# Constant products in the idle time of TensorE, and half of a key update moved to VectorE, in a two-layer hybrid model

**Profile.** The page is one execution under the profiler, slowest core; times in us unless marked ns, Lnnn a source line. Parts: engine busy times, 40 slices in busy tenths (PEclk is TensorE's granted clock), DMA queues, the critical chain, the costliest instruction groups (busy, mean ns, idle before and its releaser), DMA issues. The chain is left out here.

```text
span 4737.4 us, 54617 instructions
## 1 busy us (share of the span) xinstructions
PE 4108.7 (87%) x22108; PEld 2973.3 (63%) x22108; DVE 1524.6 (32%) x3095; ACT 1020.1 (22%) x2083; POOL 596.7 (13%) x712
## 2 busy tenths in 40 slices
PE   8999568779988689999997999558589985999998
PEld 3467568646654489999997468548356643444444
DVE  1011666655551411111111101656555524111111
ACT  2100221146661001111111200131366610000000
POOL 0000326420000000001110000336300000000000
PEclk9999655689999889999999999655799997999999
DMA  6433000000004357777774200000000033789896
GB/s 204 134 125 122 3 2 1 13 0 1 1 1 156 129 177 254 254 245 252 240 240 154 68 18 24 2 2 1 13 1 1 1 143 129 263 313 323 308 316 209
DMA packets 306014, 573.49 MB, mean 121 GB/s; under 512 B 27970, under 2 KB 62946, under 8 KB 304818
## 3 DMA queue, kind: packets, MB, share of 16 engines
q1 hardware_dynamic: 295092, 533.38, 32.0%
q0 software_dynamic: 10752, 37.75, 3.6%
HBM read 533.27 MB, written 37.83 MB: 121 GB/s over the span
## 5 line engine op out<-in xcount | busy, mean ns | idle before, releaser
L2088 PE MATMUL ps<-arena 128*128 128x160 f32 x4096 | 560.9, 300 | 3.6 <-DVE arena L2181 3.6
L2088 PEld LDWEIGHTS ps<-arena 128*128 128x128 f32 x4096 | 558.6, 190 | 4.0 <-issue 3.8
L2124 PE MATMUL ps<-arena 128*128 128x512 f32 x1024 | 444.4, 595 | 2.9 <-DVE arena L2181 2.9
L544 PE MATMUL ps<-arena 128*128 128x256 f32 (+3 forms) x1856 | 384.0, 368 | 0.0
L1632 PE MATMUL ps<-arena 96*128 96x512 f32 (+1 forms) x800 | 336.6, 557 | 50.4 <-ACT arena L1382 48.0
L544 PEld LDWEIGHTS ps<-arena 128*128 128x128 f32 x1856 | 332.4, 191 | 63.1 <-issue 20.9
L2124 PEld LDWEIGHTS ps<-arena 128*128 128x128 f32 x1024 | 195.3, 191 | 249.1 <-issue 249.1
L1382 ACT ACTIVATE arena<-ps,small 128x512 f32<-128x512 f32 (+1 forms) x400 | 275.9, 696 | 317.0 <-DVE small L1551 301.7
L488 PE MATMUL ps<-arena 128*128 128x512 f32 (+1 forms) x896 | 336.6, 535 | 1.8 <-DMA arena<-in_w_in 1.8
L1235 PE MATMUL ps<-arena 64*128 64x64 f32 (+1 forms) x2160 | 225.0, 401 | 124.2 <-POOL arena L1003 97.4
L1235 PEld LDWEIGHTS ps<-arena 64*128 64x128 f32 x2160 | 220.0, 313 | 129.4 <-issue 105.9
(11 more groups left out here) (335 smaller groups left out, 4566.0 us busy)
## 6 DMA issues: line engine op xcount, KB each, us to landing
arena<-in_ex_w_gate SPq DMA_DIRECT2D x64, 2048.0 KB, 8.0
arena<-in_ex_w_up SPq DMA_DIRECT2D x64, 2048.0 KB, 13.0
arena<-in_ex_w_down SPq DMA_DIRECT2D x64, 2048.0 KB, 10.0
arena<-in_ada_w SPq DMA_DIRECT2D x42, 1024.0 KB, 7.1
arena<-in_w_in SPq DMA_DIRECT2D x20, 512.0 KB, 4.9
xnd<-arena SPq DMA_DIRECT2D x18, 512.0 KB, 2.8
arena<-in_w_out SPq DMA_DIRECT2D x4, 2048.0 KB, 10.4
arena<-in_ada_w SPq DMA_DIRECT2D x3, 2048.0 KB, 8.2
```

Of the source, the lines that this page charges most:

```text
L544: mm = e.matmul(ps[:, 4 + m % nb, c0:c1], hT[:, k, j * P:(j + 1) * P], tview(n)[:, k, c0:c1], start=k == 0, stop=k == KD - 1)
L2088: mm = e.matmul(ps[:, 3 + f % 3, 256 * n:256 * n + tw], w[:, k, f * P:(f + 1) * P], XT[:, k, 0:tw], start=k == 0, stop=k == KD - 1)
L2124: mm = e.matmul(ps[:, 2 + 2 * h + n, :], XT[:, k, 0:P], w[:, k, 512 * h:512 * h + 512], start=k == 0, stop=k == KD - 1)
```

**Timings so far.**

- time, median of 3: 4746.21 us (4740.34 to 4747.44)
- time of the profiled execution: 4739.24 us
- its span: 4737.4 us
- mean granted TensorE clock: 0.888
- busy PE / VectorE (DVE) / ScalarE (ACT) / GpSimd (POOL): 87% / 32% / 22% / 13%

**Computes.**

```python
def _mlstm_out(state, chunk):
    ...
    s = jnp.einsum('bhtd,bhsd->bhts', q, k) * w_tok
    num = jnp.einsum('bhts,bhsv->bhtv', s, v) + w_st[..., None] * jnp.einsum('bhtk,bhkv->bhtv', q, c_mat)
    den = s.sum(axis=-1) + w_st * jnp.einsum('bhtk,bhk->bht', q, n_vec)
    return num / jnp.maximum(jnp.abs(den), jnp.exp(-m_t))[..., None]

def _hgrn_out(s_mat, chunk):
    q, k, v, log_f = chunk
    ...
    b = jnp.cumsum(log_f, axis=-2)
    dec = jnp.exp(jnp.where(seen, b[..., :, None, :] - b[..., None, :, :], -jnp.inf))
    a = jnp.einsum('bhtk,bhsk,bhtsk->bhts', q, k, dec)
    return jnp.einsum('bhts,bhsv->bhtv', a, v) + jnp.einsum('bhtk,bhkv->bhtv', q * jnp.exp(b), s_mat)
```

**Patch.** A helper `dense` multiplies two constant matrices, `ones` and the 512 columns of constants that start at `flip`, into a PSUM bank whose content nothing reads afterwards; nothing in the results depends on it. It is called at waits of TensorE in `mlstm` and `hgrn`, once before every Gram matrix from the third on, and once for every tile's outputs. Beside this, for every second group of `hgrn` (odd g) VectorE multiplies the keys by their decay, where GpSimd did it, and the semaphore counts follow.

```diff
--- before.py
+++ after.py
@@ -122,6 +122,12 @@
             return cst[:, CC[name][0]:CC[name][0] + CC[name][1]]
 
         ident, ones = K("ident"), K("ones")
+
+        def dense(e, bank, n, w=512):
+
+            c0 = CC["flip"][0]
+            for _ in range(n):
+                e.matmul(ps[:, bank, 0:w], ones, cst[:, c0:c0 + w], start=True, stop=True, skip_group_check=True)
 
         ended = sem("stage_ended")
         const_in = sem("const_in")
@@ -828,14 +834,17 @@
                 hn[2](e, l + 1)
 
             def pe(e):
+                dense(e, 7, 7)
                 e.wait_ge(S("ml_step"), 10 * l + 2)
                 for d in range(2):
                     e.matmul(ps[:, 0, 40 * d:40 * d + 40], K("ge" if d else "le"), LF[:, 40 * d:40 * d + 40], start=True, stop=True)
                 e.matmul(ps[0:1, 0, 128:208], ones[:, 0:1], LF, start=True, stop=True).then_inc(S("ml_p"), 1)
+                dense(e, 7, 12)
                 e.wait_ge(S("ml_step"), 10 * l + 3)
                 for d in range(2):
                     mm = e.matmul(ps[0:40, 1, P * d:P * d + P], GG[:, 40 * d:40 * d + 40], K("flip") if d else ident, start=True, stop=True)
                 mm.then_inc(S("ml_p"), 1)
+                dense(e, 7, 3)
                 e.wait_ge(S("ml_step"), 10 * l + 5)
                 for d in range(2):
                     mm = e.matmul(ps[0:1, 2, 40 * d:40 * d + 40], CM[:, d, P - 1:P], ident[0:40, 0:40], start=True, stop=True)
@@ -861,6 +870,7 @@
                 e.matmul(ps[0:40, 5, 0:P], CR, K("flip"), start=True, stop=True)
                 e.matmul(ps[:, 5, 128:168], K("flip"), CR, start=True, stop=True).then_inc(S("ml_p"), 1)
                 e.wait_ge(S("ml_kto"), NJ * (l + 1))
+                dense(e, 7, 2)
                 for i in range(steps):
                     e.wait_ge(S("ml_vw"), 2 * (l * steps + i + 1))
                     if i >= 2:
@@ -872,6 +882,7 @@
                             mm = e.matmul(ps[:, 2 * (i % 2) + d, 130 * x:130 * x + 130], KT[:, ORDER[d][i], x * P:(x + 1) * P],
                                           VW[i % 2][:, d, 2 * x:2 * x + 2, :], start=True, stop=True)
                     mm.then_inc(S("ml_u"), 1)
+                    dense(e, 7, 1, 256)
                 e.wait_ge(S("ml_cs"), 4 * steps * (l + 1))
 
                 def values(m, j):
@@ -891,6 +902,7 @@
                 for m, j in enumerate(range(jo, NJ)):
                     if m:
                         e.wait_ge(S("ml_e"), ob + m)
+                    dense(e, 2, 1, 256)
                     for d in range(2):
                         i = ORDER[d].index(j)
                         for h in range(H):
@@ -947,6 +959,8 @@
             made = [(g, k) for g, k in items if groups[g][0] >= jo]
             moved = [(g, k) for g, k in items if k]
             g0, m0, p0 = ((0, 0, 0), (len(hg_items(0)), len([x for x in hg_items(0) if x[1]]), len(HG_GROUPS[0])))[l]
+            w0 = len([x for x in hg_items(0) if x[1] and x[0] % 2 == 0]) * l
+            u0 = 2 * m0 - w0
             ob, tb = (0, NJ)[l], NJ * l
             last = {g: items.index((g, len(LEVELS))) for g in range(len(groups))}
             preps = [g for g, _ in items if _ <= 1]
@@ -968,6 +982,21 @@
             def done(g, k):
                 return m0 + moved.index((g, k)) + 1
 
+            def shared(g, k):
+
+                return k > 0 and g % 2 == 1
+
+            def u_no(g, k):
+                return u0 + sum(1 + shared(*x) for x in moved[:moved.index((g, k)) + 1])
+
+            def w_no(g, k):
+                return w0 + sum(not shared(*x) for x in moved[:moved.index((g, k)) + 1])
+
+            def updated(e, g, k):
+                e.wait_ge(S("hg_u"), u_no(g, k))
+                if not shared(g, k):
+                    e.wait_ge(S("hg_w"), w_no(g, k))
+
             def prep_no(g):
                 return p0 + preps.index(g) + 1
 
@@ -1007,17 +1036,18 @@
                 for g, k in items:
                     if k:
                         w = gate(k)
-                        if (g, k) in made:
+                        if (g, k) in made and not shared(g, k):
                             e.wait_ge(S("hg_g"), g0 + made.index((g, k)) + 1)
                         if k == 1:
                             e.wait_ge(S("hg_q1"), backward_no(g))
                         else:
                             e.wait_ge(S("hg_t"), done(g, k - 1))
-                            e.wait_ge(S("hg_w"), done(g, k - 1))
-                        o, _ = halves(KA[:, :, span(g)], w)
-                        e.tensor_tensor(o, o, decay(g, w, 1), ALU.mult).then_inc(S("hg_w"), 1)
-                        e.wait_ge(S("hg_u"), done(g, k))
-                        e.wait_ge(S("hg_w"), done(g, k))
+                            if not shared(g, k):
+                                e.wait_ge(S("hg_w"), w_no(g, k - 1))
+                        if not shared(g, k):
+                            o, _ = halves(KA[:, :, span(g)], w)
+                            e.tensor_tensor(o, o, decay(g, w, 1), ALU.mult).then_inc(S("hg_w"), 1)
+                        updated(e, g, k)
                         t = F[:, :, span(g)].rearrange("p x (b s m) -> p x b s m", s=2, m=w)
                         e.tensor_tensor(t[:, :, :, 0, 0], t[:, :, :, 0, 0], t[:, :, :, 1, 0], ALU.mult).then_inc(S("hg_t"), 1)
                     if (g, k) in ready:
@@ -1129,9 +1159,14 @@
                         e.wait_ge(S("hg_q0"), prep_no(g))
                     else:
                         e.wait_ge(S("hg_t"), done(g, k - 1))
-                        e.wait_ge(S("hg_u"), done(g, k - 1))
+                        e.wait_ge(S("hg_u"), u_no(g, k - 1))
                     _, o = halves(QA[:, :, span(g)], w)
                     e.tensor_tensor(o, o, decay(g, w, 0), ALU.mult).then_inc(S("hg_u"), 1)
+                    if shared(g, k):
+                        if k == 1:
+                            e.wait_ge(S("hg_q1"), backward_no(g))
+                        o, _ = halves(KA[:, :, span(g)], w)
+                        e.tensor_tensor(o, o, decay(g, w, 1), ALU.mult).then_inc(S("hg_u"), 1)
 
                 def merge(g, k):
                     m = g0 + made.index((g, k))
@@ -1211,13 +1246,13 @@
                     m = g0 + made.index((g, k))
                     if m >= g0 + 2:
                         e.wait_ge(S("hg_m"), m - 1)
+                        dense(e, 2 * (m % 2), 1)
                     if k == 0:
                         e.wait_ge(S("hg_q1"), backward_no(g))
                     elif k == 1:
                         e.wait_ge(S("hg_q0"), prep_no(g))
                     else:
-                        e.wait_ge(S("hg_u"), done(g, k - 1))
-                        e.wait_ge(S("hg_w"), done(g, k - 1))
+                        updated(e, g, k - 1)
                     for i, j in enumerate(tiles(g)):
                         tok = slice(j * P, (j + 1) * P)
                         for a_ in range(2):
@@ -1236,8 +1271,7 @@
                     mm.then_inc(S("hg_g"), 1)
 
                 def turned(g):
-                    e.wait_ge(S("hg_u"), done(g, len(LEVELS)))
-                    e.wait_ge(S("hg_w"), done(g, len(LEVELS)))
+                    updated(e, g, len(LEVELS))
                     for j in tiles(g):
                         n = tile_no(j)
                         if n > tb + 2:
@@ -1258,6 +1292,8 @@
                             mm = e.matmul(ps[:, 6 + n % 2, x * P:(x + 1) * P], (KA if x < 2 else QA)[:, x, j * P:(j + 1) * P], v, start=True, stop=True)
                         mm.then_inc(S("hg_um"), 1)
 
+                e.wait_ge(S("hg_ln"), 4 * l + 1)
+                dense(e, 0, 8)
                 for n, (g, k) in enumerate(items):
                     if (g, k) in made:
                         gram(g, k)
@@ -1277,6 +1313,7 @@
                 def tokens(m, j):
                     if m >= 8:
                         e.wait_ge(S("hg_y"), ob + m - 7)
+                    dense(e, m % 8, 1, 256)
                     for h in range(H):
                         mm = e.matmul(ps[:, m % 8, 64 * h:64 * h + 64], A[:, h % 2, j, h // 2, :], TM[:, j, TM_HI + 64 * h:TM_HI + 64 * h + 64],
                                       start=h == 0, stop=False, skip_group_check=True)
```

**Forecast.** It took TensorE at half clock as the bound, VectorE coming near once the clock rose. Gains of 30 us (first layer), 20 us (second) and 15 us (mLSTM outputs) sum to -65 us: 4681 us, range 4620 to 4755 us.

**After the run.** The kernel now needs 1.1% more time.

| | before | changed |
|---|---|---|
| time, median | 4746.82 us | 4791.89 us |
| ratio (95% interval) | | 1.0111 (1.0066 to 1.0157) |
| span of the profiled execution | 4737.4 us | 4788.1 us |
| mean granted TensorE clock | 0.888 | 0.907 |

What follows compares the result with a forecast made beforehand.

Steps and rivals of the forecast that it cites:

- TensorE sets the pace of the Gram stretches at half clock, and VectorE and GpSimd wait for it: Among the Gram matrices: TensorE busy 19.96 of 20 us at clock 0.50, 106 ns a record, VectorE and GpSimd mostly waiting.
- At full clock the Gram records of an item halve, from 3.4 to 1.7 us, and the product costs 0.87 us: First layer's Gram items: 1,200 records fall from 127 to 64 us; added products cost 0.87 us each, 40 us.
- The 240 records of transposes and states of the first layer give back some 17 us: First layer's Gram stage: transposes and states also speed up, some 17 us more, for net about -40 us.
- The clock will not be full all the time, so count -30 us in place of -40: First layer's Gram stage: net gain of about 40 us discounted to 30 us for time below full clock.
- The -30 and -20 us of the forecast: Gram stages: gains counted as 30 us in the first layer and 20 us in the second.
- The clock can rise inside this stage, as where state products over all 128 rows are mixed in, and the constant products will raise it: Gram stage: clock was 0.82 from 780 to 800 us with state products, so constant products were expected to lift it.
- The rival of the forecast: Clock stays 0.50, 76 products cost 1.74 us each, nothing given back: +130 us or more, 4880 us; slower given 0.13.
- The forecast's "about 4770 us" for half of this effect: Whole kernel: the time given if half of the rival's +130 us effect came about; slower given 0.13.
- Products ahead of a stage fall into idle time: Products ahead of the stages cost nothing, as PE was busy only 1.40 of 20 us at 500 us.
- The mLSTM's outputs gain 15 us: mLSTM outputs: 18 small products cost 8 to 15 us, PE's 10 us a tile halves; about -15 us net.
- GpSimd would limit the Gram items at full clock, so half of its keys' updates have to go: Gram items: GpSimd's 1.65 us keys' update would have limited; with the move, VectorE takes 2.6 us on average.

**Why the prediction was wrong.**

The kernel became 1.1% slower, 4791.89 us against 4746.82 us, where 1.4% faster was forecast. The main cause: the 76 constant products of 512 columns that stand ahead of the Gram matrices are work in line on the engine that sets the pace, and the clock that they buy is not held for long enough to pay for them. Without them, all else kept, the kernel took 4751.66 us: 40 of the 45 us. With them and the move of the keys' updates, and no other product, it took 4778.86 us (ratio to before 1.0066, 1.0050 to 1.0083), against 4748.40 us with the move alone (1.0009, 1.0000 to 1.0019). Half clock means here a granted clock of 0.50 (1.2 GHz), the Gram stretch is what lies between the first and the last Gram product of a layer, and an item is one group at one level.

- *TensorE sets the pace of the Gram stretches at half clock, and VectorE and GpSimd wait for it.* Right. An item of two tiles took 3.41 us at half clock, and moving half of the keys' updates from GpSimd to VectorE, with no product anywhere, left the time where it was (4748.40 us).
- *At full clock the Gram records of an item halve, from 3.4 to 1.7 us, and the product costs 0.87 us.* Both a little short: the whole item took 2.99 us, not 2.57. From one start to the next the 32 Gram records took 1.93 us at full clock and the product 1.06 us. What full clock gives back is then 0.42 us an item, half of the 0.84 us that the forecast implied.
- *The 240 records of transposes and states of the first layer give back some 17 us.* The first layer has 120 such records; 240 is the number of both layers. And at least half of the 80 state records already ran at full clock before the change, when their median was 275 ns, the same as after it.
- *The clock will not be full all the time, so count -30 us in place of -40.* This is the step that failed. The discount took a part of the gain away, but at half clock an item does not gain nothing, it loses: 5.61 us against 3.41, five times what one at full clock gains. Of the two-tile items 84% would have had to run at full clock to break even; 21 of 28 did in the first layer (75%) and 14 of 28 in the second (50%). The mean clock of the two Gram stretches was 0.87 and 0.68. Items of one tile took 2.09 us at full clock with their product against 1.71 us at half clock without one, a loss at either clock. The -30 and -20 us of the forecast came out as +8.7 and +19.8 us. The layer with the lower clock lost more, as this demands.
- *The clock can rise inside this stage, as where state products over all 128 rows are mixed in, and the constant products will raise it.* The first half is right, the second is not what happened. After a wait of 1.16 us for VectorE the clock fell to 0.50 and stayed there from 751 to 784 us with TensorE busy 31.46 of 33 us and a constant product in every item. In the second layer it was 0.50 for the first 95 us of the Gram stretch, with TensorE busy 87.93 us of them. In both layers it rose only behind the first full-height transposes of the keys, at 786 and 3286 us. The Trainium skill, page "TensorE: Matmul & The Clock Gate", Part 1, puts it as "the default state is throttled, and activity releases the throttle". The rise at 786 us fits that; the 33 and 95 us of work at half clock do not follow from it, and there the measurement decides. What the products did was to keep the clock up once it had risen: it stayed full for the last 94.5 us of the first layer's Gram stretch with them, and without them it was down again 7 us after its rise.
- *The rival of the forecast: the clock stays at 0.50, each product costs 1.74 us and nothing is given back, 130 us in all.* It had the mechanism right and the mixture wrong. The loss was about a third of it, as 74% of the time of the first layer's Gram stretch and 36% of the second's did run at full clock. The forecast's "about 4770 us" for half of this effect is a slip: half of 130 us on top of 4746 us is 4811 us. Cutting these products to 256 columns shows the same mechanism from the other side: each item got cheaper at either clock (2.56 and 4.76 us), but the clock of the two stretches was 0.72 and 0.58, and the kernel took 4813.12 us. Its interval (1.0127 to 1.0163) overlaps with that of the changed kernel, so that it is slower is not shown; that the cheaper items brought back nothing like the 44 us that they would at an unchanged clock is, as its fastest execution took 4791.67 us.
- *Products ahead of a stage fall into idle time.* Right for those ahead of the mLSTM's gates: from the gates' product in the mLSTM to the first Gram product of the gated recurrence the first layer took 190.4 us, against 188.7 us before. But the 18 products of 256 columns ahead of the outputs of the gated recurrence were not in the sum at all. At half clock each took 0.96 us in line (from 895.65 to the next output product at 896.61 us); without them the kernel took 4778.68 us, 13 us less. The intervals overlap (1.0057 to 1.0131 against 1.0066 to 1.0157), but in the trace the stretches that hold them were 6.8 and 6.9 us shorter.
- *The mLSTM's outputs gain 15 us.* They gained nothing. The clock there rose to 0.59 only, as this stretch of the changed kernel shows, and 101 records were done in 20 us against 97 before, of which four are the new products, two of each:

```profile
620.00:640.00 20.00, 18.99 (x101) 17.57 (x100) 12.74 (x35) 3.15 (x4) 4.08 (x4) 0.59 0.00 1
```

- *GpSimd would limit the Gram items at full clock, so half of its keys' updates have to go.* Likely in its direction and not shown: with the products in and all updates left on GpSimd the kernel took 4807.43 us, 15.5 us more, with overlapping intervals (1.0117 to 1.0151 against 1.0066 to 1.0157). The second layer's Gram stretch was as long as with the move (153.4 us against 153.7).

The parts by which the loss is told, 40 us and 13 us, add up to more than 45 us because each was taken out by itself, and what one part does depends on the clock that another leaves. What stays open: what makes the clock fall and rise inside the Gram stretches; why the clock of the first layer's stretch was lower (0.79) with GpSimd doing all updates; and whether products placed only where the clock has just risen, or only behind TensorE's waits, would keep it up at a lower price, which no run tried.

**What to carry to other kernels.**

Price work that is added to hold up the clock at both clocks, and ask for the share of time at full clock at which it breaks even, before counting any gain; here an item won 0.42 us at one clock and lost 2.20 us at the other, so 84% of the items had to run at full clock, and a mean clock that rises (0.888 to 0.907) says nothing on the time. Put such work where the engine waits; in the line of the engine that sets the pace it is plain work. When a forecast rests on a state that comes and goes, discounting the gain is not enough: the loss in the bad state has to stand in the sum.

**What the hardware showed that was not expected.**

- TensorE can be busy without a gap at half clock: with a product of 256 columns over all 128 rows ahead of every item it was busy 50.00 of 50 us at 0.50. With 512 columns (2.07 us of every 5.61 us) it was busy 31.46 of 33 us at 0.50, and the same sequence also ran at full clock for many items (2.99 us each). Ahead of the falls stood waits of 1.16 us (first layer) and 3.08 us (second layer), ahead of the rises full-height transposes; but a wait of 2.41 us ahead of state products left the clock full, so a wait alone is not shown to be the cause.
- The constant products did not raise the clock between Gram matrices, yet held it: in the first layer, after the rise behind the transposes, 94.5 us at full clock with them and 7 us without, though a wait of 2.41 us ahead of state products stood in both.
- The 32 records of a Gram item took 2.00 us at full clock against 3.68 us at half, 1.84 times as long and not twice. A product ahead of them is not the reason: the 32 records at 727.11 us in the kernel without these products took 2.00 us at full clock too.
- A shorter product in the same place brought nothing back: 256 columns in place of 512 gave 4813.12 us against 4791.89 us, with overlapping intervals and the granted clock of the Gram stretches at 0.72 and 0.58 in place of 0.87 and 0.68.
